# A quarter of the chunks' operands is asked for ahead of the gate's table, and masked behind the chunk's pairs

## The chip, the cores and the metric

The kernel runs on the 8 cores of one Trainium2 chip. Each core has five engines that run their own instruction streams and meet at semaphores: TensorE (PE, the matrix multiplies), VectorE (DVE), ScalarE (ACT), GpSimd (POOL) and SyncE (SP), which here does nothing but issue DMAs. All cores run the same program; they share no semaphores and differ only in their inputs: core n computes the last 128 of its first 128(n+1) tokens, placed at the end of a 1024-token window. The metric is the device time in microseconds of the slowest core.

## The reference, cut to what matters

Two blocks of a model run one after the other over 1024 tokens of width 1024. The change lies in the first block's token mixer, a recurrence with 8 heads of width 64:

```python
p = einsum('btd,de->bte', xn, w_in)              # 3 x 512 convolution columns, then r, k, v, wd, ad, gd
...
g = sigmoid(gd) @ g2                             # the gate; gd is 160 wide, g2 is 160 x 512
kk = normalised(k4 * k_k);  k4 = k4 * (1 + (a4 - 1) * k_a)
def step(S, inp):                                # over all 1024 tokens
    sa = einsum('bhvk,bhk->bhv', S, -kk_t)
    S = S * w_t + sa[..., None] * (kk_t * a_t) + v_t[..., None] * k_t
    return S, einsum('bhvk,bhk->bhv', S, r_t)
y_b = head_group_norm(y) + bonus;  y_b = y_b * g
out = concatenate([y_a, y_b]) @ w_out            # y_a is the convolution branch
```

After it come a feed-forward block, an attention block and a second feed-forward block, which the change does not touch.

## The kernel before, in words

**Phases.** The input projection comes first: 29 weight units (`UNITS_IN1`), 128 columns each, against all tokens, where each weight and each activation is split into a high and a low part and three products are summed. SP loads a unit of weights into `w_raw`, POOL or ACT writes `w_hi`, POOL writes `w_lo`, PE multiplies. The last two units are the gate's columns gd; `last_two` does them half by half. Then follows the recurrence, with the first part of the output projection laid between its steps, then the group norm's second half, the rest of the output projection, and the other blocks.

**The recurrence.** It does not go token by token: the tokens are cut into 16 chunks of 64 (`NCH`), and a chunk costs three dependent steps on PE, each done for two streams `s` of four heads. Step z multiplies the state `s_m` by `kap` and adds a product with v. Step u multiplies the result by an inverse matrix `inv_all`. Step s forms the new state and the chunk's output. Between them DVE copies z and u out of the accumulator (L1579), adds the new state (L1593) and scales it (L1596), and masks the next chunk's pair products (`masked_pairs`, L1564). PE waits for each of these. Beside the dependent products PE does what the next chunk needs: `turn_chunk` (L774, beside z), `pair_products` (L760 and part of L741, beside u), and for every second chunk `off_first` (L785, beside z) and `off_second` (L797), which fill in blocks of the inverse from `w_all`. It also does, at fixed places, the output projection's early part (`fill`, L837) and the gate's products (`gate_products`, L855). In chunk 1 the order on PE is: z, u, two gate steps (four matmuls), s, and then 24 fill steps.

**The operands by quarters.** `kap`, `bet` and `w_all` were written to DRAM during the preparation and come back into SBUF in four quarters of four chunks each (`GR = 4`): `chunks_reload(g)`, L526 and L528, four DMAs of together 1.5 MB. Each quarter of `w_all` must be masked once by DVE, `keep_off(g)`, L1519. PE's `off_first` for the first two chunks of a quarter waits for that mask: in chunk 2 for quarter 1, in chunk 6 for quarter 2, in chunk 10 for quarter 3. No other wait on PE covers quarter 1's data before that.

**What sets the order around the change.** SP's queue is written out by hand. `first_reload` issues quarter 0, the convolution's first half (`conv_half(0)`, L519), then the gate's table `g2` (L540), and then quarter 1. The table goes into memory that DVE's last shift reads, so SP waits for that shift (`d_sh` 14, L1376 writing `sg`) before it issues it. Quarter 1 also waits for PE's u step of chunk 0. The next weight loads (L512) stand behind all of this in the queue. On DVE, `keep_off(g + 1)` is the first instruction of chunks 1, 5 and 9, ahead of the copy of z. On ACT, chunk 0 ends with `conv_hi(0)` (L2212) and the gate's second sigmoid (L2179), which the first gate products need; POOL's `ya_lo` (L609) follows `conv_hi` and is what the first fill steps need.

Of the kernel before, what the change touches and what calls it, by code (L numbers as in the profile page):

```python
# [45 lines left out]
NCH = T // CH  # L46
# [131 lines left out]
def build_program(nc, x_in, p_in, weights, params, consts, dists, w2_in, a2_in, g2_in, eye_in, own_w, gain_in, out):  # L178
    ctx = ExitStack()
    with ctx:  # L180
# [202 lines left out]
        GR = 4  # L383
# [124 lines left out]
        @block.sync  # L508
        def _(sp):
            def load(n, s):  # L510

                sp.dma_start(w_raw[s][:].rearrange("p k m -> p (k m)"), weights[n]).then_inc(w_landed[s], 16)  # L512

            def conv_half(b):
                if b == 0:
                    sp.wait_ge(ya_out, 16 * NP)
                else:
                    sp.wait_ge(*p_tp.at(NCH // 2 - 1, "t", 1))
                sp.dma_start(ya_raw[b][:, :, :], ya_scr[:, :, HALVES[b]].rearrange("i p t -> p i t")).then_inc(ya_in, 16)  # L519

            def chunks_reload(g):

                n = T // GR
                t = slice(g * n, g * n + n)
                for dst, src in ((kap, kap_scr), (bet, bet_scr)):
                    sp.dma_start(dst[:, :, t], src[:, :, t].rearrange("i p t -> p i t")).then_inc(chunks_in[g], 16)  # L526
                for hh in range(2):
                    sp.dma_start(w_all[:].rearrange("p i c t -> p i (c t)")[half_of(1 - hh), :, t],  # L528
                                 wall_scr[:, half_of(hh), t].rearrange("i p t -> p i t")).then_inc(chunks_in[g], 16)

            def first_reload():

                for out in (kap_out, bet_out, wall_out):
                    sp.wait_ge(out, 16 * NP)
                sp.wait_ge(u1_half_read, 1)
                chunks_reload(0)
                sp.wait_ge(w_used, UNITS_IN1)
                conv_half(0)
                sp.wait_ge(*d_sh.at(14, "mix"))
                sp.dma_start(g2[:], g2_in).then_inc(g2_in_sem, 16)  # L540
                sp.wait_ge(*p_r.at(0, "u", 1))
                chunks_reload(1)

            sp.dma_start(par[:], params).then_inc(par_in, 16)
            for m in range(KT):
                sp.dma_start(x0[:, m, :], x_in[m]).then_inc(x_ld[m], 16)
                if m == 0:
                    load(0, 0)
                if m == 2:
                    load(1, 1)  # L550
                if m == 3:
                    sp.dma_start(cst[:], consts).then_inc(consts_in, 16)
            for dst, src in ((w2[:], w2_in), (a2[:], a2_in)):
                sp.dma_start(dst, src).then_inc(tables_in, 16)
            for i in range(1, UNITS // 2):
                for s in range(2):
                    sp.wait_ge(w_ready, 2 * i + s - 1)
                    load(2 * i + s, s)
                    if 2 * i + s == UNITS_IN1 + 1:
                        first_reload()  # L560
                    if 2 * i + s == U_OUT1 + 4:
                        chunks_reload(2)
                    if 2 * i + s == U_OUT1 + 5:
                        conv_half(1)
                    if 2 * i + s == U_OUT1 + 6:
                        chunks_reload(3)
                        sp.dma_start(dist[:], dists).then_inc(dist_in, 16)

            for n in range(OWN_UNITS):
                if n == 0:  # L570
                    sp.wait_ge(*d_h2.at(2 * KT - 1, "res"))
                if n == 3:
                    sp.wait_ge(w_used, UNITS)
                if n >= RING:
                    sp.wait_ge(own_used, n - RING + 1)
                sp.dma_start(ring[n % RING][:], own_w[n]).then_inc(own_landed[n % RING], 16)
            sp.wait_ge(*d_ow.at(0, "out0"))
            sp.dma_start(out[:, 0:HT], result[:, 0:HT]).then_inc(stored, 16)
            sp.wait_ge(stored, 32)
# [738 lines left out]
        def _(dve):  # L1318
# [195 lines left out]
            def keep_off(g):  # L1514

                n = NCH // GR
                dve.wait_ge(chunks_in[g], 16 * 4)
                w = w_all[:, :, n * g:n * g + n, :]
                V.tensor_tensor(w, w, off_mask.unsqueeze(1).unsqueeze(1).broadcast_to([P, NP, n, CH]), ALU.mult).then_inc(*d_ri.inc(f"off{g}"))  # L1519
# [31 lines left out]
            def gn_slot(c, slot):  # L1551

                if c - 1 in GN_ENDS and slot == 0:
                    normed_lo(0, GN_ENDS.index(c - 1))
                if c in GN_ENDS and slot < 4:
                    head_norm(0, GN_ENDS.index(c), slot)
                if c in GN_MEANS and slot == 2:
                    centre(0, GN_MEANS.index(c))

            def masked_pairs(c, s):  # L1560
                dve.wait_ge(*p_tp.at(c, "m", s))
                if c > 1:
                    dve.wait_ge(*p_o.at(c - 2, "out", s))
                V.tensor_tensor(pairs[c % 2][:, s], region(s, 4, 3), pair_mask, ALU.mult).then_inc(*d_pr.inc("m", s))  # L1564
# [5 lines left out]
                masked_pairs(0, s)  # L1570
            dve.wait_ge(*d_ri.at(0, "s"))
            for c in range(NCH):
                if c and c % (NCH // GR) == 1 and c < NCH - NCH // GR:
                    keep_off(c // (NCH // GR) + 1)

                def copied(name, q, dst):
                    for s in range(2):
                        dve.wait_ge(*p_r.at(c, name, s))
                        V.tensor_copy(pair(dst, s), region(s, q)).then_inc(*d_r.inc(name, s))  # L1579

                copied("z", 8, z_m)
                copied("u", 9, u_m)
                gn_slot(c, 0)
                gn_slot(c, 1)
                if c + 1 < NCH:
                    masked_pairs(c + 1, 0)
                if c == 0:
                    mixed_in(14, 14, sg[:, 1, :])
                gn_slot(c, 2)
                old, new = s_m[c % 2], s_m[(c + 1) % 2]  # L1590
                for s in range(2):
                    dve.wait_ge(*p_r.at(c, "s", s))
                    V.tensor_tensor(pair(new, s), region(s, 3), pair(old, s), ALU.add).then_inc(*d_r.inc("add", s))  # L1593
                for s in range(2):
                    dve.wait_ge(*d_r.at(c, "add", s))
                    V.tensor_tensor(pair(new, s), pair(new, s), g_end[:, 2 * s:2 * s + 2, c:c + 1].broadcast_to([P, 2, CH]), ALU.mult)\  # L1596
                        .then_inc(*d_r.inc("s", s))
                gn_slot(c, 3)
                if c + 1 < NCH:
                    masked_pairs(c + 1, 1)  # L1600
                gn_slot(c, 4)


# [1108 lines left out]
```

## Time and profile before

| what | value |
|---|---|
| median of 3 runs, slowest core | 1776.04 us (1775.81 to 1777.44) |
| the profiled execution, slowest core | 1791.91 us |
| its span, core 2 | 1789.8 us |
| spans of the 8 cores | 1761.0 to 1789.8 us |
| PE busy | 1706.2 us (95%) |
| DVE busy | 1039.0 us (58%) |
| ACT busy | 540.8 us (30%) |
| the recurrence, first to last copy of z, core 2 | 354.4 to 534.1 us |
| DMA queue of SP (q1) | 137.44 MB, 24.1% of 16 engines' span |

PE is busy for 95% of the span, so the time is set by PE's work and by the few places where PE stands. Shares of the whole span do not show such a place; the waits and the order of events in a window do. Windows and times below count from the first instruction of the core named. Where no core is named it is core 2, the slowest.

### The profile page before, as it was taken

What the parts mean: (1) busy time and instruction counts of PE and PEld (TensorE: products, weight loads), DVE (VectorE), ACT (ScalarE), POOL (GpSimd) and SP (SyncE); (2) the same over time, 40 slices, a digit from 0 to 9 for tenths busy, and PEclk for the clock granted to TensorE, in tenths of its full rate; (3) what the DMA queues carried; (4) which work ended last, traced back from release to release, by engine and by line L of the source; (5) the groups of instructions that cost most, each with busy time, mean ns of one, the idle gap of its engine ahead of it and who ended that gap; (6) DMA issues with size and microseconds to landing.
All of it is one profiled execution on the core that took longest, in us unless ns stands there. A gap on an engine that the chain in (4) does not pass through costs nothing.

```text
span 1789.8 us, 24663 instructions; the slowest of 8 cores (1761.0 to 1789.8 us)
## 1 busy us (share of the span) xinstructions
PE 1706.2 (95%) x10670; PEld 1318.4 (74%) x10670; DVE 1039.0 (58%) x1099; ACT 540.8 (30%) x705; POOL 425.6 (24%) x170
## 2 busy tenths in 40 slices
PE   7999999969897999999999999999999899999998
PEld 5777788857675658888888888888887477666675
DVE  5566789523355477575575575575575653233784
ACT  5443311223352352111111111111111650033674
POOL 2443332322323502222222222222221244100000
PEclk9999999989998888899999999999999999999999
DMA  6123343443416501111111111111111012493893
GB/s 190 37 89 100 94 154 106 130 126 124 124 62 188 153 12 48 48 47 48 47 48 48 47 48 49 54 48 51 47 48 36 24 37 81 123 341 115 294 332 126
DMA packets 77594, 175.61 MB, mean 98 GB/s; under 512 B 26408, under 2 KB 32936, under 8 KB 77488
## 3 DMA queue, kind: packets, MB, share of 16 engines
q1 hardware_dynamic: 43312, 137.44, 24.1%
q10 hardware_dynamic: 34176, 36.61, 6.7%
q8 instruction: 84, 1.38, 0.3%
q14 instruction: 22, 0.18, 0.0%
HBM read 154.07 MB, written 19.92 MB: 97 GB/s over the span
## 4 chain that ended last, share of the span: by engine, by line
PE 86%; DVE 5%; DMA 4%; ACT 2%; issue 1%; POOL 1%; SPq 0%; ACTq 0%; DVEq 0%; POOLq 0%
PE ps L626 41%; PE ps L1010 12%; PE ps L1080 4%; PE ps L1251 4%; PE ps L837 3%; PE ps L741 2%; PE ps L967 2%; PE ps L1027 2%; PE ps L1113 2%; PE ps L1127 2%; PE ps L980 2%; PE ps L648 1%; PE ps L683 1%; DMA o<-o_scr 1%; PE ps L1046 1%
## 5 line engine op out<-in xcount | busy, mean ns | idle before, releaser
L599 POOL TENSOR_TENSOR w_lo<-w_raw,w_hi 128x1024 fp32r<-128x1024 f32 x118 | 297.7, 2523 | 653.8 <-ACT w_hi L2155 650.2
L626 PE MATMUL ps<-u_hi,w_hi 128*128 128x512 f32 x1072 | 339.5, 398 | 12.2 <-DVE w_lo L1335 10.7
L626 PE MATMUL ps<-u_lo,w_hi 128*128 128x512 f32 x1072 | 333.9, 393 | 0.0
L626 PE MATMUL ps<-u_hi,w_lo 128*128 128x512 f32 x1072 | 333.5, 393 | 0.0
L626 PEld LDWEIGHTS ps<-u_hi,w_hi 128*128 128x128 f32 x1072 | 203.4, 190 | 60.4 <-DVE w_lo L1335 10.7
L626 PEld LDWEIGHTS ps<-u_lo,w_hi 128*128 128x128 f32 x1072 | 203.9, 190 | 42.7
L626 PEld LDWEIGHTS ps<-u_hi,w_lo 128*128 128x128 f32 x1072 | 203.9, 190 | 42.7
L588 POOL TENSOR_TENSOR w_hi<-w_raw,cst 128x1024 fp32r<-128x1024 f32 x46 | 118.9, 2585 | 426.2 <-PE ps L626 147.7
L2155 ACT ACTIVATE w_hi<-w_raw 128x1024 fp32r<-128x1024 f32 x72 | 76.2, 1058 | 341.3 <-PE ps L626 248.7
L1699 DVE TENSOR_TENSOR o<-o,ps 128x1024 f32<-128x1024 f32 x72 | 87.6, 1217 | 45.5 <-PE ps L1010 45.0
L1010 PE MATMUL ps<-f_hi,w_hi 128*128 128x512 f32 x320 | 100.8, 396 | 0.1
L1010 PE MATMUL ps<-f_lo,w_hi 128*128 128x512 f32 x320 | 99.9, 394 | 0.0
L1010 PE MATMUL ps<-f_hi,w_lo 128*128 128x512 f32 x320 | 99.8, 394 | 0.0
L1704 DVE TENSOR_TENSOR fpg<-ps,rs 128x1024 f32<-128x1024 f32 x22 | 27.0, 1226 | 103.0 <-PE ps L626 102.9
L1335 DVE TENSOR_TENSOR own_lo<-ring,own_hi 128x1024 fp32r<-128x1024 f32 x64 | 75.2, 1221 | 15.4 <-ACT own_hi L2474 13.6
L1708 DVE TENSOR_TENSOR fpu<-ps,rs 128x1024 f32<-128x1024 f32 x22 | 27.0, 1226 | 87.6 <-PE ps L626 87.6
L2375 ACT ACTIVATE f_hi<-sq 128x1024 fp32r<-128x1024 f32 x21 | 22.3, 1061 | 177.0 <-DVE sq L1750 177.0
L1010 PEld LDWEIGHTS ps<-f_hi,w_hi 128*128 128x128 f32 x320 | 60.4, 191 | 15.6 <-DVE o L1699 3.5
L1010 PEld LDWEIGHTS ps<-f_lo,w_hi 128*128 128x128 f32 x320 | 61.1, 191 | 12.8
L1010 PEld LDWEIGHTS ps<-f_hi,w_lo 128*128 128x128 f32 x320 | 61.0, 191 | 12.8
L2474 ACT ACTIVATE own_hi<-ring 128x1024 fp32r<-128x1024 f32 x64 | 65.8, 1056 | 14.3 <-PE ps L1251 14.3
L1679 DVE TENSOR_SCALAR sums<-fpg,par 128x1024 f32<-128x1024 f32 x22 | 63.3, 2879 | 0.8
(365 smaller groups left out, 2909.8 us busy)
## 6 DMA issues: line engine op xcount, KB each, us to landing
w_raw<-weights SPq DMA_DIRECT2D x120, 512.0 KB, 3.7
ring<-own_weights SPq DMA_DIRECT2D x114, 512.0 KB, 11.4
x<-xT SPq DMA_DIRECT2D x8, 512.0 KB, 12.3
o_scr<-o_st ACTq DMA_DIRECT2D x16, 256.0 KB, 2.8
o<-o_scr ACTq DMA_DIRECT2D x2, 2048.0 KB, 21.2
h<-xT ACTq DMA_DIRECT2D x8, 512.0 KB, 9.3
bon_scr<-q ACTq DMA_DIRECT2D x4, 512.0 KB, 2.7
kap_scr<-k_st ACTq DMA_DIRECT2D x4, 512.0 KB, 2.8
```

Of the source, the lines that this page charges most:

```text
L588: return nc.gpsimd.tensor_tensor(dst, src, ones, ALU.mult)
L599: nc.gpsimd.tensor_tensor(w_lo[s][:], w_raw[s][:], w_hi[s][:].bitcast(F32), ALU.subtract).then_inc(w_ready, 1)
L626: ins = mm(acc[:, c], w[s][:, k, :], x[:, c], start=start and j == 0, stop=stop and j == 2)
L837: ins = mm(ps[1][:, HT:], w[n % 2][:, NP * (j % 2) + k, :], x[b][:, k, :], start=k + q == 0, stop=k == NP - 1 and q == 2)
L1010: ins = mm(ps[2 + m % 2][:, c], w[u % 2][:, 4 * t + g, :], x[:, b, c], start=t + q == 0, stop=t == 1 and q == 2)
L1080: ins = mm(ps[j % 2][:, c], w[n % 2][:, k, :], x[:, k, c], start=k == 0 and q == 0, stop=k == KT - 1 and q == 2)
L1251: ins = mm(acc[:, c], x[:, k, :], w[:, c], start=first and k + j == 0, stop=last and k == KT - 1 and j == 2)
L1335: return V.tensor_tensor(dst, src, hi.bitcast(F32), ALU.subtract)
L1679: V.tensor_scalar(dst[:], src[:, 2:], par[:, bass.ds(tile_ + fc + 4 * NF1, 1)], par[:, bass.ds(tile_ + PAR["ffn_conv_b"], 1)], ALU.mult, A ...
L1699: V.tensor_tensor(o1[:, m, :], o1[:, m, :], ps[2 + m % 2][:], ALU.add).then_inc(*d_fa.inc(f"add{m}"))
L2155: A(w_hi[n % 2][:], w_raw[n % 2][:], ACT.Copy).then_inc(*a_wh.inc("hi"))
L2474: A(own_hi[n % HB][:], ring[n % RING][:], ACT.Copy).then_inc(*a_wh.inc("hi"))
```

## The change

SP issues quarter 1 ahead of the gate's table, and lets it wait for PE's first z step (`z` of chunk 0, first stream) instead of the u step of that chunk. The table still waits for the last shift. DVE's `keep_off(g + 1)` moves from the start of chunks 1, 5 and 9 to their end, behind the second `masked_pairs` of the next chunk. No instruction is added or taken away on any engine.

```diff
@@ first_reload, on SP
                 chunks_reload(0)
                 sp.wait_ge(w_used, UNITS_IN1)
                 conv_half(0)
+                sp.wait_ge(*p_r.at(0, "z", 0))
+                chunks_reload(1)
                 sp.wait_ge(*d_sh.at(14, "mix"))
                 sp.dma_start(g2[:], g2_in).then_inc(g2_in_sem, 16)
-                sp.wait_ge(*p_r.at(0, "u", 1))
-                chunks_reload(1)
@@ the recurrence, on DVE
             for c in range(NCH):
-                if c and c % (NCH // GR) == 1 and c < NCH - NCH // GR:
-                    keep_off(c // (NCH // GR) + 1)
-
...
                 if c + 1 < NCH:
                     masked_pairs(c + 1, 1)
+                if c and c % (NCH // GR) == 1 and c < NCH - NCH // GR:
+                    keep_off(c // (NCH // GR) + 1)
                 gn_slot(c, 4)
```

On SP, at the end of the input projection, this is the difference of the two orders (`ya_raw` is the convolution's half, `g` the gate's table, `w_raw` the next weights):

```order
 L528 DMA w_all<-wall_scr 64x4x256 x2
 L519 DMA ya_raw_84<-ya_scr 128x4x512
-L540 DMA g_83<-g2p 128x1024
-L526 DMA kap_r<-kap_scr 128x4x256
-L526 DMA bet<-bet_scr 128x4x256
-L528 DMA w_all<-wall_scr 64x4x256 x2
+L526 DMA kap_r<-kap_scr 128x4x256
+L526 DMA bet<-bet_scr 128x4x256
+L528 DMA w_all<-wall_scr 64x4x256 x2
+L542 DMA g_83<-g2p 128x1024
 L512 DMA w_raw_50<-weights 128x1024
 L512 DMA w_raw_49<-weights 128x1024
```

The four DMAs of quarter 1 now stand ahead of the table; the weight loads stay behind both. On DVE, in the kernel before, the end of chunk 0 and all of chunk 1 read so:

```order
L1564 TENSOR_TENSOR pairs1_107<-ps2,cst_56 128x384
L1519 TENSOR_TENSOR w_all_98<-w_all_98,cst_56 128x4x256
L1579 COPY z_m_112<-ps1 128x128
L1579 COPY z_m_112<-ps3 128x128
L1579 COPY u_m_113<-ps1 128x128
L1579 COPY u_m_113<-ps3 128x128
L1564 TENSOR_TENSOR pairs0_106<-ps0,cst_56 128x384
L1593 TENSOR_TENSOR s_m0_110<-ps0,s_m1_111 128x128
L1593 TENSOR_TENSOR s_m0_110<-ps2,s_m1_111 128x128
L1596 TENSOR_TENSOR s_m0_110<-s_m0_110,g_end_97 128x128 x2
L1564 TENSOR_TENSOR pairs0_106<-ps2,cst_56 128x384
```

The same stretch with the change (lines below L1573 are three lower there: the copies are L1576, the state's sum and scaling L1590 and L1593):

```order
L1564 TENSOR_TENSOR pairs1_107<-ps2,cst_56 128x384
L1576 COPY z_m_112<-ps1 128x128
L1576 COPY z_m_112<-ps3 128x128
L1576 COPY u_m_113<-ps1 128x128
L1576 COPY u_m_113<-ps3 128x128
L1564 TENSOR_TENSOR pairs0_106<-ps0,cst_56 128x384
L1590 TENSOR_TENSOR s_m0_110<-ps0,s_m1_111 128x128
L1590 TENSOR_TENSOR s_m0_110<-ps2,s_m1_111 128x128
L1593 TENSOR_TENSOR s_m0_110<-s_m0_110,g_end_97 128x128 x2
L1564 TENSOR_TENSOR pairs0_106<-ps2,cst_56 128x384
L1519 TENSOR_TENSOR w_all_98<-w_all_98,cst_56 128x4x256
```

The mask, L1519, moved from ahead of chunk 1's copies of z to ahead of chunk 2's. Chunks 5 and 9 change in the same way.

## Rows read from the trace of the kernel before

**Rows 1.** The page: busy us (share of the span) and instructions of each engine.
```profile
PE 1706.2 (95%) x10670; PEld 1318.4 (74%) x10670; DVE 1039.0 (58%) x1099; ACT 540.8 (30%) x705; POOL 425.6 (24%) x170
```

**Rows 2.** Cores: span and mean granted TensorE clock, two of the eight.
```profile
core 2: 1789.8 us, clock 0.969
...
core 5: 1770.9 us, clock 0.985
```

**Rows 3.** Timeline, DVE: start us, length us, instruction, [idle before it <- releaser].
```profile
373.82 1.23 DVE L1519 TENSOR_TENSOR w_all<-w_all,cst 128x1024 f32<-128x1024 f32 x1 [11.34 <-DMA w_all<-wall_scr]
...
431.67 0.55 DVE L1564 TENSOR_TENSOR pairs<-ps,cst 128x384 f32<-128x384 f32 x1
433.61 0.29 DVE L1579 COPY z_m<-ps 128x128 f32<-128x128 f32 x1 [1.40 <-PE ps L741]
```

**Rows 4.** Timeline, PE, chunks 1 and 2.
```profile
364.29 0.68 PE L774 MATMUL ps<-cst,kv 64*64 64x64 f32 x8
375.31 0.48 PE L760 MATMUL ps<-kap_r,kv 64*64 64x128 f32 x2 [10.34 <-DVE z_m L1579]
...
378.06 3.39 PE L855 MATMUL ps<-sg,g 128*128 128x512 f32 x4
...
382.94 0.50 PE L837 MATMUL ps<-ya_hi,w_hi 128*128 128x512 f32 x1
...
391.96 0.27 PE L741 MATMUL ps<-z_m,inv_all 64*64 64x64 f32 x2
...
393.52 0.50 PE L837 MATMUL ps<-ya_hi,w_hi 128*128 128x512 f32 x1
...
395.02 1.88 PE L855 MATMUL ps<-sg,g 128*128 128x512 f32 x4
...
433.60 0.55 PE L785 MATMUL ps<-inv_all,w_all 64*64 64x32 f32 x14
```

**Rows 5.** Windows: busy us of each engine, PEclk, DMA share, GB/s.
```profile
368.00:374.00 6.00, 0.00 (x0) 0.00 (x0) 0.17 (x1) 0.00 (x0) 1.80 (x1) 0.50 1.03 262
375.00:378.00 3.00, 2.69 (x48) 2.64 (x48) 0.96 (x6) 0.00 (x0) 0.00 (x0) 0.50 0.03 11
382.00:384.00 2.00, 2.00 (x60) 1.74 (x52) 1.45 (x5) 1.05 (x3) 0.00 (x0) 1.00 0.03 8
```

**Rows 6.** Timeline, SP: the DMAs that it issues.
```profile
360.61 0.35 SPq L540 DMA_DIRECT2D g<-g2p  x1
361.01 0.43 SPq L526 DMA_DIRECT2D kap_r<-kap_scr  x1
```

**Rows 7.** DMA issues, 355 to 376 us: KB each, median us to landing.
```profile
w_raw<-weights SPq DMA_DIRECT2D x2, 512.0 KB, 10.4
g<-g2p SPq DMA_DIRECT2D x1, 512.0 KB, 5.0
```

**Rows 8.** Timeline, DVE, ACT and POOL: the copy of chunk 0's z, the sigmoid, `ya_lo`.
```profile
354.42 0.29 DVE L1579 COPY z_m<-ps 128x128 f32<-128x128 f32 x1 [2.58 <-PE ps L741]
...
365.13 1.04 ACT L2179 ACTIVATE sg<-sg 128x1024 f32<-128x1024 f32 x1
...
365.30 4.50 POOL L609 TENSOR_TENSOR ya_lo<-ya_raw,ya_hi 128x2048 fp32r<-128x2048 f32 x1 [12.17 <-ACT ya_hi L2212]
```

**Rows 9.** Timeline, PE, in chunk 3: cores 2 and 5.
```profile
403.99 0.27 PE L741 MATMUL ps<-turns,pairs 64*64 64x64 f32 x1 [1.95 <-issue]
403.04 0.27 PE L741 MATMUL ps<-turns,pairs 64*64 64x64 f32 x1 [2.50 <-issue]
```

**Rows 10.** Timeline, PE, in chunk 1 of core 5.
```profile
365.86 0.47 PE L774 MATMUL ps<-cst,kv 64*64 64x64 f32 x2 [2.11 <-issue]
373.73 0.48 PE L760 MATMUL ps<-kap_r,kv 64*64 64x128 f32 x2 [7.41 <-DVE z_m L1579]
```

**Rows 11.** Windows of 640 to 760 us: core 2, then core 6.
```profile
640.00:760.00 120.00, 119.14 (x429) 92.95 (x429) 77.19 (x73) 33.84 (x41) 20.81 (x8) 0.82 0.12 36
640.00:760.00 120.00, 118.29 (x505) 94.50 (x505) 81.78 (x68) 31.69 (x35) 24.94 (x10) 1.00 0.14 44
```

## The prediction, made before the changed kernel ran

> **What bounds the kernel now.** I read the page first: PE is busy for 1706.2 of 1789.8 us, 95% [rows 1], so a gain can come only from a place where PE stands still or runs slowly. The list of the cores came second, because the slowest core is the metric: core 2 has a lower granted clock, 0.969, than core 5, 0.985 [rows 2]. Third was the timeline of DVE around the edited instructions. DVE reaches the mask of quarter 1 in chunk 1 and waits 11.34 us for the DMA that brings `w_all`, until 373.82 [rows 3]. Behind the mask on the same engine stand the copies of chunk 1's z. PE finished its z step at 364.29 + 0.68 = 364.97 and waits for those copies: 10.34 us, until 375.31 [rows 4]. So one transfer stops DVE, and DVE stops PE. The data that DVE waits for is not used by PE until chunk 2.
>
> The wait costs more than its length. In 368 to 374 the granted clock is 0.50, the 1.2 GHz level, and it is still 0.50 in 375 to 378, when PE works again; in 382 to 384 it is back at 1.00 [rows 5]. The four gate matmuls of chunk 1 take 3.39 us, those of chunk 2 take 1.88 us [rows 4].
>
> **What the change removes, core 2.** (a) The wait itself: 10.34 us. (b) The u step at half clock: from 375.31 to the gate's first matmul at 378.06 are 2.75 us; the u step of chunk 2 takes 393.52 - 391.96 = 1.56 us; 1.2 us less. (c) The gate's four matmuls: 3.39 - 1.88 = 1.5 us less [rows 4]. Together 13.0 us. The step after them is not counted, since it runs at the higher clock already by the shape of rows 5.
>
> **Does quarter 1 come in time?** It now waits for the z step's first stream of chunk 0, which DVE copies at 354.42 [rows 8]. So its first DMA goes out at about 354.5 instead of 361.01 [rows 6], 6.5 us earlier. From that issue to the end of the wait were 12.8 us before (373.82 - 361.01), with the table ahead of it in the queue and two weight loads behind. Even if it needs as long again, it is there at 367.3. DVE now comes to the mask only behind the s step and the second masking of chunk 1. On the forecast timeline below that is about 370.5. The wait is gone with 3 us to spare, and the mask alone would have hidden only part of it: both halves of the change are needed for the whole.
>
> **What is late next.** In the new timeline PE ends z of chunk 1 at 364.97 and u 1.3 to 1.56 us later, at 366.3 to 366.5. The gate's matmuls need the sigmoid, which ends at 365.13 + 1.04 = 366.17 [rows 8]: no wait, or 0.1 us. They need the table too. It was issued at 360.61 [rows 6] and landed 5.0 us later [rows 7], at 365.6, but with an idle queue before it. Its issue time stays, since it hangs on the last shift. Now 1.5 MB stand ahead of it, which at the 262 GB/s of the burst [rows 5] take 6.0 us from 354.5, to 360.5. So the table meets a queue that has just emptied: 0 to 1 us late; I take 0.2. PE then does gate (1.88) and s (1.56, from 378.06 + 3.39 to 382.94, [rows 4]) and ends at about 369.9. The fill steps need POOL's `ya_lo`, which ends at 365.30 + 4.50 = 369.80 [rows 8]: no wait worth counting. The fill steps started at 382.94 before, so 12.8 us are left of 13.0.
>
> The Trainium skill, DMA: Bandwidth & Descriptors, section Queues, rings and completion order, says that descriptors of one issuing engine's row are consumed in ring order on each DMA engine. By that rule the table cannot overtake what is left of quarter 1, which the trace of before could not show, since nothing stood ahead of the table there. It is why a rival below is given to it.
>
> **What it adds.** No instruction. But the burst of quarter 1 used to fall into a stretch in which PE stood; now it falls under PE's work. What that costs shows at quarter 2, which is loaded under PE's work already: in chunk 3's z step PE stands for 1.95 us in core 2 and 2.50 us in core 5 with no semaphore to name, only "issue" [rows 9]. In chunk 1 of core 5 the same kind of gap is there, 2.11 us, ahead of the wait (7.41 us, shorter by as much) and so free of charge today [rows 10]. Core 2 has none there. The nearest rows bound this term: below, 0 (core 2 keeps no gap); above, two gaps of 2.5, 5 us. I take 2 us, one gap, for core 2. In core 5 the gap is there already, so its sum is 7.41 + 1.2 + 1.5 = 10.1 us. Core 2 gives 12.8 - 2 = 10.8 us. The forecast is 10.5 us.
>
> I read the gap as a fetch of PE's code that stands behind data. The Trainium skill, Runtime: NRT & Kernel Launch, section Instruction fetch mechanics, says that code comes in 16 KiB blocks over a DMA queue while the block before runs, so that crossing a boundary is mostly hidden. The trace disagrees where the DMA engines are full (1.95 and 2.50 us). By the page the term is 0, the sum for core 2 is 12.8, and the time 1763.2; that is the first rival.
>
> **Edits that I cost at nothing.** The masks of quarters 2 and 3 move from ahead of chunk 5's and 9's copies of z to ahead of chunk 6's and 10's. In chunk 6 DVE is done with the masking at 431.67 + 0.55 = 432.22, then idles 1.40 us until 433.61 [rows 3]. A mask of 1.23 us fits into that with 0.2 us left. PE's `off_first`, which needs the mask, starts at 433.60 [rows 4], against the mask's end at about 433.45. If the cover is gone it costs 0.2 us once or twice. The weight loads stand behind the same DMAs as before. On SP nothing is queued behind the new wait for z but the table, whose own wait ends later.
>
> **Against which time.** The profiled execution took 1791.91 us with core 2 at 1789.8, 15.9 us above the median of 1776.04. The windows tell why: from 640 to 760 core 2 has a granted clock of 0.82, core 6 of 1.00 [rows 11]. Core 5, without that, spans 1770.9 [rows 2]; with the 2.1 us around the span that is 1773.0, near the median. The stretch that changes is alike in all cores, so I subtract from the median: 1776.04 - 10.5 = **1765.5 us**. Everything behind chunk 1 hangs on what comes before it through waits, so the shift should pass on to the end.
>
> **Rivals.**
> 1. No gap at all: the burst, now 3 us and more ahead of chunk 1's end, disturbs nothing. For it: core 2 has no gap in chunk 1 today. Against: the place is the same in program order as in core 5, and DMA engines are as full. 1776.0 - 12.8 = 1763.2 us.
> 2. The wait moves to the gate: the table is held back by quarter 1 and shares the engines with the weights behind it. The weights landed after 10.4 us [rows 7]; a table that takes as long lands at 371.0, 4.8 us later than the sigmoid. With the gap, which then hides in the wait, 12.8 - 4.8 = 8.0, and with a second gap 5.5: 1768 to 1770.5 us.
> 3. The change doesn't do what it says: SP reaches the new wait late, or quarter 1 again lands after DVE comes to it. It would need 16 us instead of 12.8. PE would lose only what is left of the wait: 1772 to 1776 us.
> 4. Slower: PE, without its pause, meets the low clock of 640 to 760 in the slowest core of the timed runs. In that stretch 0.82 against 1.00 is 0.18 of 120 us, 21.6 us [rows 11]. The median of before has at most 3 us of it (1776.0 - 1773.0). Then 1765.5 + 21.6 - 3 = 1784 us. It decides if more than half of the timed runs show it. For it: two executions of one program need not get the same clock. Against: the change alters 13 of 360 us ahead of that stretch, and nothing in it.
>
> **How the numbers follow.** Forecast 0.60 (1764 to 1768), rival 1 0.14, rival 2 0.13, rival 3 0.05, rival 4 0.06; 0.02 is left for what I have not seen. What a measurement of this kernel can tell from no change is 0.2%, 3.6 us. Faster: 0.60 + 0.14 + 0.13 and a third of rival 3, 0.88. Same: the rest of rival 3 and half of what I have not seen, 0.05. Slower: 0.07. The range goes from a core with no gap and another 1.7 us of noise, 1761.5, to the upper end of rival 2, 1771.
>
> **What would show it.** L1519 in chunk 1 has no DMA wait and starts near 370 us; L760 in chunk 1 follows L774 without a wait for DVE; the gate's matmuls of chunk 1 take 1.7 to 1.9 us and the clock stays at 1.00 from 362 to 380; an "issue" gap of about 2 us stands in chunk 1's z step in most cores; chunk 2's first copy of z comes 10 to 11 us earlier than before and the recurrence's length behind it is unchanged. A wait for `g` or `sg` ahead of L855 of over 1 us would show rival 2. If the chunks behind chunk 2 take longer than before, the gain is given back later and my last step is wrong.

## The result and the profile after

| | before | after |
|---|---|---|
| median, slowest core | 1778.73 us (9 runs) | 1772.88 us (9 runs) |
| ratio after to before | | 0.9971, 95% interval 0.9961 to 0.9982 |
| the same in a later session | 1776.37 us (15 runs) | 1773.48 us (11 runs), ratio 0.9979, 0.9967 to 0.9990 |
| the profiled execution, slowest core's span | 1789.8 us | 1770.1 us |
| PE busy | 1706.2 us (95%) | 1688.3 us (95%) |
| chunk 0's to chunk 2's first copy of z, mean of 8 cores (least, most) | 33.8 us (32.7, 36.0) | 29.1 us (27.7, 30.4) |
| chunk 2's to chunk 15's first copy of z, the same | 142.6 us (139.0, 144.5) | 144.9 us (139.7, 150.0) |

Some executions of either kernel take some 30 to 230 us more, with a lower clock in the cores of one die; the ratios leave them out, the medians don't.

The change gains 0.29%, about 5 us. I had forecast 10.5 us, 0.59%, and a range of 1761.5 to 1771.0 us. The sign was right and the size was about twice too large. The median of the changed kernel, 1772.88 us, lies above the range. The two profiled executions differ by more than the change is worth, because core 2 ran at a low clock in 640 to 760 us in the one of before [rows 11]. So I read the gain in the stretch that changes, in all eight cores: two rows of the table above, each taken from the DVE timelines as in [rows 3] and [rows 8].

The wait that the change was to remove is gone. This is DVE in core 5 of the kernel after, in chunk 1: the second masking, then the mask of quarter 1.

```profile
375.77 0.55 DVE L1564 TENSOR_TENSOR pairs<-ps,cst 128x384 f32<-128x384 f32 x1
376.24 1.22 DVE L1519 TENSOR_TENSOR w_all<-w_all,cst 128x1024 f32<-128x1024 f32 x1
```

L1519 has no idle time before it, where [rows 3] had 11.34 us. But it starts at 376, not at 370.5 as on my timeline. The rows of PE in the same core say where the time went:

```profile
360.69 0.27 PE L741 MATMUL ps<-u_m,turns 64*64 64x64 f32 x2 [1.28 <-issue]
363.07 0.27 PE L774 MATMUL ps<-cst,bet 64*64 64x64 f32 x2 [1.21 <-ACT inv_all L2200]
367.42 0.37 PE L774 MATMUL ps<-cst,kv 64*64 64x64 f32 x1 [1.67 <-issue]
...
370.38 3.50 PE L855 MATMUL ps<-sg,g 128*128 128x512 f32 x4
```

Two gaps marked "issue" stand there, one in chunk 0's s step and one in chunk 1's z step. The gate's four matmuls take 3.50 us in this core, as long as before (3.49 in core 5; 3.39 in core 2, [rows 4]), and not the 1.88 us of the full clock. It is the worst of the eight: the others take 1.98 to 3.28 us, 2.8 us in the mean of all, against 3.1 before. The windows of the same core show the clock and the DMA engines. The columns are those of [rows 5]; the fences below have them too.

```profile
354.00:360.00 6.00, 4.84 (x196) 4.48 (x189) 3.03 (x7) 2.63 (x6) 0.00 (x0) 1.00 0.80 240
360.00:366.00 6.00, 3.85 (x125) 3.51 (x125) 1.75 (x6) 3.96 (x7) 0.72 (x1) 0.77 0.95 265
366.00:372.00 6.00, 4.58 (x52) 3.68 (x53) 1.05 (x3) 1.13 (x3) 3.78 (x1) 0.50 0.08 28
372.00:378.00 6.00, 6.00 (x95) 4.00 (x93) 2.58 (x6) 1.05 (x3) 0.00 (x0) 0.88 0.13 46
```

The DMA engines are full from 356 to 366, now under PE's work. PE is busy for 3.85 of the 6 us from 360 to 366, and the granted clock has fallen to 0.50, the 1.2 GHz level, by the time the gate runs.

SP does what the change says. These are its issues in core 5, and of the same core the DMAs' landings in 352 to 380 us (KB each, median us to landing):

```profile
354.08 0.36 SPq L526 DMA_DIRECT2D kap_r<-kap_scr  x1
...
355.04 1.23 SPq L528 DMA_DIRECT2D w_all<-wall_scr  x2
359.04 0.35 SPq L542 DMA_DIRECT2D g<-g2p  x1
...
w_all<-wall_scr SPq DMA_DIRECT2D x2, 256.0 KB, 6.2
g<-g2p SPq DMA_DIRECT2D x1, 512.0 KB, 6.0
```

Quarter 1 is there at about 362, the table at 365.0 (359.04 + 6.0). The waits of PE in 354 to 380 us name neither of them, nor the sigmoid.

### The profile page after: what moved, and what is told of

Read it like the earlier page. It is cut to its first block, busy times and chain, and to the rows that moved or that the text cites. A ratio compares the mean times of both kernels' runs of the same rounds, so it can differ in the third digit from the quotient of the medians.

```text
span 1770.1 us, 24663 instructions; the slowest of 8 cores (1758.2 to 1770.1 us)
## 1 busy us (share of the span) xinstructions
PE 1688.3 (95%) x10670; PEld 1304.6 (74%) x10670; DVE 1038.1 (59%) x1099; ACT 540.5 (31%) x705; POOL 426.2 (24%) x170
## 3 DMA queue, kind: packets, MB, share of 16 engines
q8 instruction: 84, 1.38, 0.3%
## 4 chain that ended last, share of the span: by engine, by line
PE 81%; DVE 10%; DMA 3%; ACT 3%; issue 2%; POOL 1%; ACTq 0%; SPq 0%; DVEq 0%; POOLq 0%
PE ps L626 35%; PE ps L1010 12%; PE ps L1080 4%; PE ps L1251 4%; PE ps L1113 3%; PE ps L837 3%; PE ps L741 2%; PE ps L1127 2%; PE ps L980 2%; PE ps L967 2%; PE ps L1027 2%; DVE blk_t L1507 2%; PE ps L648 1%; DVE blk_x L1510 1%; PE ps L774 1%
## 5 line engine op out<-in xcount | busy, mean ns | idle before, releaser
L626 PE MATMUL ps<-u_hi,w_hi 128*128 128x512 f32 x1072 | 336.9, 395 | 14.2 <-DVE w_lo L1335 11.6
```

Of the source, the lines that this page charges most:

```text
L626: ins = mm(acc[:, c], w[s][:, k, :], x[:, c], start=start and j == 0, stop=stop and j == 2)
```

## The experiments

Theory A, formed from these rows: PE stands where it crosses into a new block of its own code while data fills the DMA engines, and its clock often falls with it. Rival B: the gaps, or the shortfall, belong to the work that stands there, to the masks' new place above all. Rival C: the early request is what brings the gain. Rival D: the clock falls in chunk 1 whether there are gaps or not. Each kernel is told by its stretch from chunk 0 to chunk 2, its stretch from chunk 2 to 15, the sum of "issue" gaps of 0.4 us and more between chunk 0's and chunk 2's first copies of z, and the time at the half clock in the same stretch, worked out from the granted clock g over a length t as 2(1 - g)t. All are means of eight cores of one profiled execution. The ratio goes to the kernel before, timed beside it.

| kernel | chunk 0 to 2 | 2 to 15 | gaps | half clock | ratio (95%) |
|---|---|---|---|---|---|
| before | 33.8 | 142.6 | 0.6 | 11.9 | |
| after | 29.1 | 144.9 | 3.7 | 10.2 | 0.9971 (0.9961 to 0.9982) |
| after, again | 28.6 | 145.2 | 3.7 | 8.9 | 0.9979 (0.9967 to 0.9990) |
| SP's half alone | 29.6 | 145.5 | 4.0 | 12.0 | 0.9961 (0.9929 to 0.9993) |
| the masks alone | 27.8 | 144.2 | 4.3 | 4.3 | 0.9942 (0.9909 to 0.9976) |
| quarter 1 at once (347 us) | 27.6 | 143.8 | 4.1 | 5.8 | 0.9963 (0.9924 to 1.0001) |
| quarter 1 with quarter 0 (338 us) | 25.0 | 142.8 | 2.1 | 3.4 | 0.9931 (0.9900 to 0.9962) |
| after, code moved by 144 rows | 26.7 | 148.7 | 3.4 | 6.0 | not timed beside it |
| after, weights later | 25.8 | 143.7 | 2.5 | 5.1 | 0.9957 (0.9939 to 0.9975) |
| quarter 1 with 0, weights later | 23.2 | 144.5 | 1.2 | 0.7 | 0.9942 (0.9926 to 0.9957) |
| quarter 1 with 0, 2 and 3 in pieces | 24.0 | 138.5 | 1.9 | 0.9 | 0.9929 (0.9913 to 0.9945) |
| the same, weights later | 23.6 | 139.4 | 1.2 | 1.7 | 0.9915 (0.9901 to 0.9929) |
| all three quarters in pieces | 23.7 | 139.7 | 0.9 | 1.6 | 0.9913 (0.9898 to 0.9929) |

### Each half alone

SP's half, with the masks where they were:

```diff
+                sp.wait_ge(*p_r.at(0, "z", 0))
+                chunks_reload(1)
                 sp.wait_ge(*d_sh.at(14, "mix"))
                 sp.dma_start(g2[:], g2_in).then_inc(g2_in_sem, 16)
-                sp.wait_ge(*p_r.at(0, "u", 1))
-                chunks_reload(1)
```

> SP's half alone: quarter 1 is asked for at chunk 0's z step, but DVE's masks stay at the start of chunks 1, 5 and 9. Theory A (the gain was cut by PE standing at the blocks of its own code, which wait behind the data, and by the clock that falls with it; the mask itself is hidden or nearly so): quarter 1 lands 6 to 8 us after it is asked for, at about 361 to 362, when DVE is just there, so the mask costs its 1.2 us and a wait of 0 to 2 us. From the first copy of z in chunk 0 to that in chunk 2 (33.8 us before, 29.1 after, means of the cores) 29.5 to 31.5; total 0.15 to 0.3% faster than before. Rival B (the shortfall comes from the masks' new place, with DVE late for chunk 2, 6 and 10): this kernel is clearly faster than the full change, 26 us or less in that stretch.

Measured: 29.6 us, ratio 0.9961. DVE in core 5, where the mask still stands ahead of chunk 1's copy:

```profile
364.10 1.22 DVE L1519 TENSOR_TENSOR w_all<-w_all,cst 128x1024 f32<-128x1024 f32 x1
366.39 0.29 DVE L1579 COPY z_m<-ps 128x128 f32<-128x128 f32 x1 [1.08 <-PE ps L741]
```

The mask has no wait here (in two other cores it waits 1.5 and 1.9 us), and the copy behind it waits for PE. Moving the masks adds nothing that these runs resolve once quarter 1 comes early: 29.1 and 28.6 us with it, 29.6 without. The stretch falls under theory A's numbers, and against rival B, which had 26 us or less. The total, 0.39% faster with an interval of 0.07 to 0.71%, is more than the 0.15 to 0.3% expected, but does not exclude them.

The masks alone, with SP's queue as before:

```diff
-                if c and c % (NCH // GR) == 1 and c < NCH - NCH // GR:
-                    keep_off(c // (NCH // GR) + 1)
...
                     masked_pairs(c + 1, 1)
+                if c and c % (NCH // GR) == 1 and c < NCH - NCH // GR:
+                    keep_off(c // (NCH // GR) + 1)
```

> DVE's half alone: the masks stand at the end of chunks 1, 5 and 9, quarter 1 is asked for where it was before, behind the gate's table. Theory A: quarter 1 lands near 372 to 374 as before, DVE comes to it at about 371 to 373, so at most 2 us of wait are left there and they lie under PE's 24 fill steps. The burst is later than with the full change, so the gap in chunk 0's s step (1.3 to 4.3 us after) goes, and the one in chunk 1's z step stays or grows to 2 to 3. Chunk 0 to chunk 2: 26.5 to 29 us, as fast as the full change or 1 to 2 us faster. Rival C (the early request is what brings the gain): 32 us or more and a DMA wait of over 5 us ahead of the mask.

Measured: 27.8 us, ratio 0.9942, against 29.1 for the full change. In core 5 the mask waits 2.19 us, and PE's gap has moved behind the gate, into chunk 1's s step (the first row is DVE, the second PE):

```profile
372.80 1.23 DVE L1519 TENSOR_TENSOR w_all<-w_all,cst 128x1024 f32<-128x1024 f32 x1 [2.19 <-DMA w_all<-wall_scr]
...
373.78 0.26 PE L741 MATMUL ps<-kap_r,s_m 64*64 64x64 f32 x1 [4.29 <-issue]
```

Rival C falls. Either half takes PE's long wait away by itself (what is left of DVE's wait, 0.6 to 3.3 us, lies under other work of PE), and both together are no better than one. I had said the opposite in the prediction ("both halves of the change are needed for the whole"). Where I placed the gap was wrong here too: in chunk 1's z step three of eight cores keep none of 0.4 us or more and the others 0.4 to 1.1 us, but one of 3.3 to 4.6 us stands in its s step in all eight. The half clock falls to 4.3 us; that gap comes late in the stretch, which may be why.

### Are the gaps PE's code?

The traces already speak for it. These are windows of core 5 of the kernel after, each from one gap to the next; the second and third columns count the matmul and weight-load rows.

```profile
360.70:367.40 6.70, 3.83 (x125) 3.50 (x125) 1.75 (x6) 4.59 (x8) 2.12 (x1) 0.69 0.79 240
367.40:396.90 29.50, 26.23 (x501) 19.73 (x501) 7.00 (x20) 7.28 (x19) 7.12 (x3) 0.90 0.38 108
396.90:438.20 41.30, 39.29 (x1004) 31.98 (x1004) 13.46 (x41) 12.37 (x34) 9.61 (x4) 0.96 0.35 107
```

The sums are 250, 1002 and 2008 rows: one, four and eight times some 251. The few that lack to 256 I take for instructions that are no rows here, such as waits. The page of the profile counts 84 code packets of together 1.38 MB, 16.4 KB each (q8, instruction). The Trainium skill, Runtime: NRT & Kernel Launch, section Instruction fetch mechanics, gives blocks of 16 KiB, that is 256 instructions; both numbers agree with it.

The DMA records settle it more directly, because the code packets are in them. These are the queues' rows of core 5 of the kernel after, in 359.5 to 364.9 us and in 364.9 to 367.4 us:

```profile
q1 hardware_dynamic: 582, 1.32, 95.5%
...
q1 hardware_dynamic: 151, 0.52, 58.6%
q8 instruction: 1, 0.02, 2.3%
```

PE entered a block at 360.69. The next packet of code started at 364.95, behind the data, and ended at 365.87; PE ran out of rows at 365.74 and went on at 367.42, 1.55 us after the packet. It is so at every gap of 0.4 us and more in the recurrence, 398 of them in the eight cores of all 13 profiles: PE goes on 0.7 to 1.9 us (median 1.4) after the end of a code packet, though these come some 7 us apart. And from the moment PE goes on into the new block, the next packet starts after 1.3 us (median of 150) where the DMA engines are under 0.2 busy in the first 2 us, and after 4.1 us (median of 141) where they are over 0.8.

The test moves the code by 36 small matmuls (144 rows) ahead of the recurrence:

```diff
             pe.wait_ge(chunks_in[0], 16 * 4)
+            for _ in range(3):
+                for q, x in enumerate((bet, k_, v_)):
+                    for j in range(2):
+                        for hh in range(2):
+                            mm(region(0, q)[half_of(hh), j, :], x[half_of(hh), j, 0:CH], ident[half_of(hh), half_of(hh)], start=True, stop=True)
```

> The full change with 36 small matmuls more on PE ahead of the recurrence's first products (they write what the first turn of chunk 0 writes again right after), 144 rows of PE and its weight loads in the trace. Theory A (PE stands at the border of a block of its own code, 256 instructions apart, when the block waits behind data): every gap marked issue moves 144 rows earlier in the program: from the s step of chunk 0 into its z or u step, from the z step of chunk 1 into the s step of chunk 0, from chunk 3's z step into its surroundings 36 matmuls earlier. In time a gap still needs the burst, so the gap in chunk 0 comes near 358 to 360 us and 1.5 to 4 us long. Rival B (the gap belongs to what PE does there, a wait or a port, not to its code): the gaps stay in chunk 0's s step, chunk 1's z step and chunk 3's z step, at the same matmul.

Measured, core 5. The first row of PE starts chunk 1's z step, the second is the gap; the window between the two is below them.

```profile
363.69 0.27 PE L774 MATMUL ps<-cst,bet 64*64 64x64 f32 x2 [1.21 <-ACT inv_all L2205]
366.45 0.26 PE L741 MATMUL ps<-s_m,kap_r 64*64 64x64 f32 x1 [2.43 <-issue]
...
363.69:366.45 2.76, 0.34 (x7) 0.20 (x8) 0.00 (x0) 2.75 (x4) 0.56 (x1) 0.73 1.02 318
```

The gap stands 15 rows behind the z step's first matmul. In the kernel after, the window from 363.07 to 367.42 holds 79 and 79 rows, 158. It moved by 143 rows where 144 were added. Counted from the program's start, core 5's two gaps stand behind rows 3979 and 4229 in the kernel after and behind 3981 and 4231 in this one: the program moved, the gaps did not. Rival B, that the gaps belong to the work, falls. In two points the expectation missed: I had named the s step of chunk 0 for it, while the block that now ends in the z step is the one that ended in it before, just earlier; and the gap in chunk 0's u step is under 1.7 us in the cores that have one, not 1.5 to 4, but for one of 3.3. The stretches changed too, without any DMA being moved: 26.7 and 148.7 us against 29.1 and 144.9, with gaps of up to 6.4 us in chunk 7. So which block meets which burst is worth several us by itself. (This kernel was profiled, not timed against the other.)

### When quarter 1 is asked for

Right behind the convolution's half:

```diff
                 conv_half(0)
-                sp.wait_ge(*p_r.at(0, "z", 0))
                 chunks_reload(1)
```

> The full change, but SP asks for quarter 1 right behind the convolution's half (about 347) instead of at chunk 0's z step (about 354). Theory A: the burst covers 349 to 359 and is over when the table goes out; the block of code due in chunk 0's s step may still stand behind it, by 0 to 1.5 us, and the one before it now may (the first products of the recurrence); the gap in chunk 1's z step stays, behind the table and the two weight loads. Chunk 0 to chunk 2: 26.5 to 28.5 us. Rival B (masks' place): no different from the full change, 29 us. Rival D (the half clock alone, whatever the gaps): 29 us with the clock at 0.50 in chunk 1.

Measured: 27.6 us, inside the expectation for theory A, but by other gaps than it named: one of 2 to 4 us stands in chunk 0's z step in all cores, where the convolution's 1 MB and quarter 1's 1.5 MB now follow each other without a pause. The gap in chunk 1's z step is gone in six cores, but three have one of 0.5 to 2.3 us in its s step. The time against before is not resolved (0.9924 to 1.0001).

Together with quarter 0, while PE still does the long matmuls of the input projection:

```diff
                 chunks_reload(0)
+                chunks_reload(1)
                 sp.wait_ge(w_used, UNITS_IN1)
                 conv_half(0)
-                sp.wait_ge(*p_r.at(0, "z", 0))
-                chunks_reload(1)
```

> The masks at their new place, and quarter 1 asked for together with quarter 0 (about 338), while PE still does the long matmuls of the input projection, where a block of code lasts tens of us. No burst of quarter 1 is left in the recurrence; the table and two weight loads remain (1.5 MB at about 360). Theory A: no gap in chunk 0's s step; the one in chunk 1's z step 0 to 1.5 us. Chunk 0 to chunk 2: 24.5 to 27 us, total 0.4 to 0.55% faster than before. Rival B: 29 us. Rival D: the clock still falls and 2.7 us of the gain are missing, 27 to 28 us.

Measured: 25.0 us, ratio 0.9931. The cores lie far apart, 21.7 to 28.1 us. Three have no gap in chunk 0 and go from chunk 0 to chunk 1 in 8.1 or 8.2 us; in four the convolution's half now stops a block in chunk 0's z step; in four, PE waits for quarter 0 itself, 1.7 to 2.5 us (at most 1.6 in any core before), since quarter 1 shares the engines with it. That wait lies ahead of the stretch measured here: the first copy of z comes at 355.2 us in the mean of the cores, 354.3 before. The total, 0.69% faster, is more than the 0.4 to 0.55% expected. Core 6 has no gap and takes 21.7 us. That is 11.6 us less than core 6 took before (33.3), close to the 12.8 that the prediction's first rival had without a gap.

### The weights behind it, and the clock

The two weight loads held until chunk 1's u step:

```diff
                 sp.dma_start(g2[:], g2_in).then_inc(g2_in_sem, 16)
+                sp.wait_ge(*p_r.at(1, "u", 1))
```

> The full change, with the two weight loads behind the table held until PE's u step of chunk 1 (1 MB less in the burst; POOL needs them only after the fill steps of chunk 1). Theory A: the block due in chunk 1's z step waits behind the table alone: its gap of 1.3 to 2.7 us shrinks to 0 to 1; the loads then come at about 368 and may hold up the next block, in chunk 1's s step. The gap in chunk 0's s step stays (1.3 to 4.3). Chunk 0 to chunk 2: 27.5 to 29.5 us (29.1 with the full change). If all gaps were to go with the weights, 25. Rival D (a half clock whatever the gaps): 29 us.

Measured: 25.8 us, better than I expected, by 3.3 us against the full change. The gap in chunk 1's z step is gone in six of eight cores; the one in chunk 0's s step stays. Ratio 0.9957; its interval overlaps that of the full change.

The same together with quarter 1 at quarter 0:

> Quarter 1 together with quarter 0 and the two weight loads held until PE's u step of chunk 1: next to the table and the convolution's half nothing loads in chunks 0 and 1. Theory A: the gap in chunk 1's z step goes (0 to 0.5 us); in the cores that have one in chunk 0's z step, behind the convolution's half, it stays; the held loads may stop a block in chunk 1's s or fill steps for 0 to 2 us. Where no gap is left the clock stays at 1.00 from chunk 0 to chunk 2 and that stretch is 21.5 to 22.5 us, as in the one core of the run before that had none (21.7). Mean of the cores 22.5 to 25 us against 25.0 with the weights at once. Rival D: the clock at 0.50 in chunk 1 without a gap.

Measured: 23.2 us. This decides on rival D. The windows are those of core 0, which has no gap:

```profile
360.00:366.00 6.00, 4.75 (x153) 3.93 (x149) 2.73 (x9) 4.96 (x9) 2.08 (x1) 1.00 0.38 98
366.00:372.00 6.00, 5.52 (x95) 3.81 (x93) 2.58 (x6) 1.44 (x4) 2.44 (x1) 1.00 0.65 216
```

The clock stays at 1.00, its gate matmuls take 1.98 us, and the stretch takes 21.7 us. So the half clock in chunk 1 is no property of the work there; rival D falls. In the 12 profiles other than that of before, 96 stretches in all, seven have no gap of 0.4 us, and all seven stay at the full clock from chunk 0 to chunk 2. But a gap does not always bring the half clock: 23 of the other 89 stretches have none of it, one with 5.2 us of gaps. What decides between them was not tested. With core 5 of the kernel after (28.7 us) the difference is 7.0 us: 1.28 + 1.67 = 2.95 us of gaps, and the rest, 4.1 us, I put to the same work at the lower clock and what waits for it, of which the gate is 3.50 - 1.98 = 1.5. Core 5's gate is the slowest of the eight; the means of the cores follow further down.

### Pieces instead of bursts

Quarter 1 with quarter 0, and quarters 2 and 3 asked for by pieces of 0.5, 0.5, 0.25 and 0.25 MB at steps of PE:

```diff
-                        chunks_reload(2)
+                        chunks_reload_spread(2, ((3, "z", 0), (3, "s", 0), (4, "z", 0)))
...
-                        chunks_reload(3)
+                        chunks_reload_spread(3, ((7, "s", 0), (8, "z", 0), (8, "s", 0)))
```

> Quarter 1 together with quarter 0, and quarters 2 and 3 asked for piece by piece (0.5, 0.5, 0.25, 0.25 MB) at PE's steps of chunks 3 and 4, 7 and 8, instead of 1.5 MB at once. Theory A: a block of code waits behind one piece at most, so the gaps in chunk 3 (1.4 to 3.9 us in all runs so far) and chunk 7 (1 to 5 us) shrink below 1 us or go, and the half clock behind them with it. Chunk 2 to chunk 15: 136 to 139 us, against 139 to 150 (mean 142.6 before). Total 0.8 to 1.0% faster than before. Rival B: the gaps in chunks 3 and 7 stay, 142 to 145 us, total as with quarter 1 moved alone, 0.7%.

Measured: 138.5 us from chunk 2 to 15, against 142.6 before and 144.9 after. Core 5 in chunk 3, where [rows 9] had the gap of 2.50 us: first the kernel before around that gap, then all of the chunk in this one.

```profile
396.00:404.00 8.00, 5.50 (x182) 4.61 (x177) 2.03 (x7) 3.31 (x10) 0.00 (x0) 0.97 0.97 281
386.00:397.00 11.00, 10.21 (x270) 7.89 (x258) 3.29 (x11) 3.33 (x8) 0.75 (x1) 1.00 0.52 144
```

The DMA engines are at 0.52 instead of 0.97, the clock stays at 1.00, and the gap is 0.79 us. Six of the eight cores have none of 0.4 us in chunk 3, none has one over 0.8. In chunk 7 all eight keep one, of 0.6 to 2.9 us, so there the pieces do only part. The ratio, 0.9929, is less than the 0.8 to 1.0% expected. It is also no better than the 0.9931 of quarter 1 with quarter 0 alone, timed beside other runs of before and with an interval of 0.9900 to 0.9962. So what the pieces bring is read from the profiled stretches (142.8 to 138.5 us) and not resolved in that pair of ratios.

> Quarter 1 together with quarter 0, quarters 2 and 3 by pieces, the two weight loads at PE's u step of chunk 1. Theory A: 23.2 us for chunk 0 to 2 as with the weights held alone, 138.5 for chunk 2 to 15 as with the pieces alone; two to four cores still wait 2 to 3 us for quarter 0 or stand in chunk 0's z step behind the convolution's half. Total 0.85 to 1.05% under the kernel before, 1759 to 1763 us.

Measured: 23.6 and 139.4 us, ratio 0.9915, at the lower edge of what was expected. Against the same kernel without the pieces the second stretch is 5.1 us shorter (144.5) and the ratio 0.0027 lower, 4.8 us, though the two intervals (0.9901 to 0.9929, 0.9926 to 0.9957) just overlap.

All three quarters in pieces, with the table between the first and the second piece of quarter 1 and the weights at chunk 1's s step:

```diff
                 sp.wait_ge(*p_r.at(0, "z", 0))
-                chunks_reload(1)
-                sp.wait_ge(*d_sh.at(14, "mix"))
-                sp.dma_start(g2[:], g2_in).then_inc(g2_in_sem, 16)
+                def between():
+                    sp.wait_ge(*d_sh.at(14, "mix"))
+                    sp.dma_start(g2[:], g2_in).then_inc(g2_in_sem, 16)
+                chunks_reload_spread(1, ((1, "z", 0), (1, "u", 0), (1, "u", 1)), between)
+                sp.wait_ge(*p_r.at(1, "s", 0))
```

> All three quarters that load under the recurrence go out piece by piece. Quarter 1: its kap at chunk 0's z step, then the table at the last shift, its bet at chunk 1's z step, w_all at the two u steps of chunk 1, the two weight loads at chunk 1's s step; quarters 2 and 3 as in the run before. Theory A: each block of code meets at most 0.5 MB in flight (the convolution's 1 MB is over by 353). Gaps in chunk 0 and 1: none or under 1 us in most cores, no wait for quarter 0, the clock at 1.00; chunk 0 to 2 in 21.7 to 23.5 us, chunk 2 to 15 in 137.5 to 139.5, slowest core 1752 to 1757, total 1.1 to 1.3% under the kernel before. Where it could miss: w_all asked for at 365 to 366 lands at 370 to 372, with DVE at the mask at 370: up to 2 us of wait, hidden under the fill steps. Rival B (gaps belong to the work, not to the data in flight): 25 us and 142 us as in the earlier runs.

Measured: 23.7 and 139.7 us, ratio 0.9913 (0.9898 to 0.9929), 1762.57 us. It misses the 1.1 to 1.3% that I expected: small gaps are left in chunks 0 and 1 (up to 1.5 us), one core keeps 1.95 us in chunk 3, and chunk 7 still costs up to 3.4 us. It is not told apart from the run before it. Both beat the kernel before and the changed one, whose two intervals begin at 0.9961 and 0.9967.

The changed kernel, timed again beside these two:

> The changed kernel once more, beside the same runs of the kernel before as the two others. 0.2 to 0.4% faster than before; chunk 0 to chunk 2 in 28.5 to 30 us as the mean of the cores, with a gap of 1.3 to 4.3 us in chunk 0's s step in all of them and the clock at 0.50 for some us in chunk 1.

Measured: ratio 0.9979, 28.6 us. One core (core 4) has only 0.41 us in chunk 0's s step, 3.26 us in chunk 1's z step, and no half clock at all; "in all of them" was wrong.

## Why the prediction was right or wrong

- **The wait, term (a), and the time of quarter 1.** Right in mechanism. The wait is gone in all cores, quarter 1 is there at about 362, and the masks' new place costs nothing that can be seen. But the term, 10.34 us, is core 2's; PE's wait was 7.4 to 10.8 us in the eight cores before, 8.9 in the mean. And each half of the change removes the wait alone; "needed for the whole" was wrong.
- **The clock, terms (b) and (c), 2.7 us.** This step failed. I took the half clock for a result of the long wait and let it go with the wait. It came back with gaps of 1 to 4 us: 10.2 us at the half clock in the mean core, against 11.9 before. That it seems a little less deceives: before, much of it lay in the wait, where PE had nothing to do. PE was busy at the half clock for 5.3 us before and for 7.9 us after (6.7 in the later session), means of the cores. So instead of giving back 2.7 us the clock took some 1.3 us more, half of 2.6, an estimate from these rows. The gate, term (c), took 2.8 us in the mean, 3.1 before, and 1.98 at the full clock (core 0 of the kernel with quarter 1 at quarter 0 and the weights later).
- **"What it adds", 2 us.** The mechanism was right and its size too small. I took one gap. There are two in most cores, 3.7 us in all (0.6 before), the first of them in chunk 0's s step, where the trace before had none, because no burst reached it. My upper bound, 5 us, holds in all eight cores, of which the worst has 4.3 us. But I counted only PE's standing and not the clock that mostly falls with it. The two errors are one: a gap costs its length and, in most cores, slow work behind it.
- **The table and the gate** (rival 2, 5.5 to 8 us). Its size is near the result, its mechanism is not: the table lands in 6.0 us and PE waits for neither it nor the sigmoid.
- **No gap at all** (rival 1). Not in this kernel. In core 6 of the kernel with quarter 1 at quarter 0 the gap-free sum came out at 11.6 us, near its 12.8.
- **"The shift should pass on to the end."** This step, too, seems to fail, by about 2 us: from chunk 2 to 15 the profiled executions show 144.9 and 145.2 us after and 142.6 before. The longer chunks are 3 and 7, where quarters 2 and 3 are loaded (chunk 7: 12.3 us before, 13.8 after, means of the cores). With those quarters in pieces the stretch is 138.5. Why these gaps grew when chunk 2 came 5 us earlier was not tested; the kernel with the code moved, 148.7 us, shows how much hangs on which block meets which burst. One profiled execution of before may also understate them: its cores range from 139.0 to 144.5 us.
- **Sum.** For chunks 0 and 1 the terms as measured are 8.9 (the wait) - 3.1 (more gaps, 3.7 against 0.6) - 1.3 (more slow work) = 4.5 us, and the stretch shows 33.8 - 29.1 = 4.7. With some 2 us lost later 2.4 are left in these two profiled executions. The timed runs give 5.1 us by the ratio of the first session (3.2 to 6.9) and 3.7 by that of the later one (1.8 to 5.9). All are far from 10.5.
- **The time itself.** It missed by 7.4 us (1772.88 - 1765.5), more than the gain did, because I subtracted from 1776.04, the median of three runs; that of nine is 1778.73.
- **A slip.** The s step from 378.06 + 3.39 to 382.94 is 1.49 us and not 1.56; nothing hangs on it.

The Trainium skill, Runtime: NRT & Kernel Launch, section Instruction fetch mechanics, says that crossing a 16 KiB block is mostly hidden. The traces agree for most blocks: the slowest core of the kernel after loads 84 packets of code, and its eight cores have three to five gaps of 0.4 us or more each, all in the recurrence. Under a burst it does not hold here: 0.7 to 5.1 us in this kernel.

## What to carry to other kernels

A transfer moved out of a wait into a stretch of many small matmuls is not free: PE's code comes through the same DMA engines as the data, and a program of small matmuls needs a new block every few microseconds (6.7 us apart in the rows above). Look for rows marked "issue" on PE and count the rows between them. If they lie a whole number of blocks apart, ask for the data in pieces, or at a time when PE does long matmuls, and when you price such a gap add the work that may then run at the lower clock.

## What the runs showed of the hardware

- Gaps at a block of code in the changed kernel, with 1.5 to 3 MB in flight, were 0.7 to 5.1 us, and up to 6.4 us with the code moved. In chunk 3, with 2 MB asked for at once, one of 1.4 to 3.9 us stood in every core of before and after; in the three kernels with quarters 2 and 3 in pieces, 23 of 24 cores had none over 0.8 us and one had 1.95.
- PE went on 0.7 to 1.9 us after the end of a 16 KB packet of code at all 398 gaps. The next packet started 1.3 us (median) after that while the DMA engines were under 0.2 busy, and 4.1 us after while they were over 0.8.
- The granted clock stood at 0.50 for 3.4 to 13.7 us in the eight cores of the changed kernel, which had 3.0 to 4.3 us of gaps each. In its second profile one core with 3.7 us of gaps stayed at 1.00, and so did every core without a gap, in the same place of the program.
- 1 MB of weights held back until chunk 1's u step was worth 3.3 us of the stretch from chunk 0 to chunk 2 (29.1 to 25.8).
